# Every second remainder of the experts' input rows: from VectorE to GpSimd, between the row fetches it issues

## The chip, the cores and the metric

The kernel runs on one core of a Trainium2 chip. The time is device microseconds of one launch. The core's engines work in parallel and meet at semaphores: TensorE (PE in the rows, its weight loads PEld), VectorE (DVE), ScalarE (ACT), GpSimd (POOL) and the sequencer that issues most DMAs (SP). Before the change three launches took 3458.99, 3461.03 and 3462.54 us, a median of 3461.03 us.

## What is computed

One step of a one-layer encoder for 1152 tokens (1024 prompt tokens and 8 x 16 sample tokens), 1024 wide: two recurrent mixers, an output projection, a layer of 16384 single-neuron experts (PEER), a gated input embedding, a last norm. The change touches the experts alone:

```
s   = einsum(q, keys)                       # two halves of 128 subkeys, top 16 of each
cs, ci = top_k(sv[first] + sv[second], 16)  # 16 of 16384 experts per token and head
g   = softmax(cs)
act = gelu(einsum('thkd,td->thk', U[eidx], x))
out = einsum('thk,thkd->td', g * act, V[eidx])
```

## The kernel before, in words

The nine token tiles of 128 are split. For six tiles (768 tokens, `TD`) the kernel is dense: it multiplies x by all of U, 128 experts (one "block") at a time, 128 blocks (`NK`), and builds a weight for each expert by one-hot products. For the other three tiles (`GT`) it gathers: GpSimd fetches the chosen row of U for each of 128 tokens (`ga.fetch`, one indirect DMA of 128 x 1024 floats), 384 fetches in all (`PICKS`), into a ring of six buffers (`RING`), and VectorE takes the dot product of row and token (`dot`). Both run in the same function, `experts`, so that the engines fill each other's gaps.

A product in full fp32 is made of three passes: each matrix is split into a rounded part "hi" and a remainder "lo", and TensorE adds hi x hi, hi x lo and lo x hi (`three_passes`, L260 to L262). For block b the steps are:

- SP loads the rows of U into `raw` (four buffers).
- VectorE turns them into `ut` (`turn`, L1505). There is one `ut`, so the turn of block b waits until the remainder of block b - 1 is done (`lo_done`).
- ScalarE rounds `ut` to `uhi` (`hi`, L1418), once TensorE is through with block b - 2 (two buffers of `uhi` and `ulo`).
- VectorE subtracts: `ulo` = `ut` - `uhi` (`lo`, L1510).
- TensorE multiplies (`product`): two halves of 24 matmuls; ScalarE applies gelu (L1424) and stores.

VectorE's order is written by hand: `turn`, then some work of another kind (`beside`), then `lo`. What stands beside defines five stages. In blocks 2 to 7 it is the choice of experts for the gathered tiles. In blocks 8 to 13 it is up to six dots a block (`DOTS_FIRST`). In blocks 14 to 61 it is three dots and, in a cycle of eight blocks, the choice of experts for one dense tile (`dense_picks`). In blocks 62 to 109 it is three dots and the one-hots (L1637, L1639) that TensorE multiplies (L1763, L1764) between the halves of `product`, in a cycle of four blocks. In blocks 110 to 125 it is four dots. Each dot (L1645) frees one ring buffer, and GpSimd's next fetch waits for that, strictly in order:

```
for m in range(PICKS):
    if m >= RING:
        e.wait_ge(ga.dotted, m - RING + 1)
    ga.fetch(nc, P.a["peer_u"][0], m, ring[m % RING], fetched[m % RING])
```

After the experts, `expert_outputs` does the same with V, and `input_embedding` ends the program.

Of the kernel before, what the change touches and what calls it, by code (L numbers as in the profile page):

```python
# [20 lines left out]
F32 = mybir.dt.float32  # L21
# [4 lines left out]
ALU = mybir.AluOpType  # L26
# [15 lines left out]
NK = 128  # L42
NN, NW = 3, T // 3
GT = 3
# [1167 lines left out]
PICKS = GT * PH * K  # L1212
# [58 lines left out]
RING = 6  # L1271
DOTS_SUB = 6
DOTS_FIRST = (0, 0, 0, 0, 0, 0, 2, 6, 6, 6, 6, 6)
# [6 lines left out]
def experts(P, xhi, xlo, plain, ga, sv, si_of, region, act_dram, w_dram, after):  # L1280
# [6 lines left out]
    nc = P.nc  # L1287
    u_v = P.a["peer_u"][0].rearrange("(e x j) d -> x e j d", e=4, j=NK)
    with ExitStack() as ctx:
        def sb(n, shape, d=F32):  # L1290
            return ctx.enter_context(nc.sbuf_tensor(f"ea_{n}", shape, d))
# [4 lines left out]
        ut = sb("ut", [128, 4, QC, 32])  # L1296
        uhi, ulo = sb("uhi", [128, 2, KC, 128], F32R), sb("ulo", [128, 2, KC, 128], F32R)
# [20 lines left out]
        ring = [P.h[:, GT + r] for r in range(RING)]  # L1318
# [6 lines left out]
        fetched = [s(f"fetched{r}") for r in range(RING)]  # L1325
        u_t, hi_done, lo_done, summed, gelued = map(s, ("u_t", "hi", "lo", "summed", "gelued"))
# [5 lines left out]
        W0 = GT + ND * Q_DENSE  # L1332
        T_STEP = 4
        Q_W = NSUB // 2
# [3 lines left out]
        DOTS_A, DOTS_W = ND * PER_A, NSUB * DOTS_SUB  # L1338
        DOTS_F = sum(DOTS_FIRST)
        DOTS_REST = (PICKS - DOTS_F - DOTS_A - DOTS_W) // (4 * Q_REST)  # L1340
        assert DOTS_F + DOTS_A + DOTS_W + DOTS_REST * 4 * Q_REST == PICKS and sum(DOTS_BATCH) == DOTS_SUB
        assert PER_A % RING == 0 and PER_W % RING == 0 and len(DOTS_STEP) == 4 * Q_DENSE

        def at_block(q, r):

            return q + r // 4, r % 4

        def chunks(x):

            return x.rearrange("p c (e x) -> p e c x", x=32)  # L1350
# [5 lines left out]
        with nc.Block() as block:  # L1356
            @block.gpsimd
            def _(e):
                nc.gpsimd.iota(iota_u, [[1, NK]], base=0, channel_multiplier=0).then_inc(made, 1)
                e.wait_ge(made, 1)  # L1360
                nc.gpsimd.tensor_copy(iota[:], iota_u.rearrange("p (n a) -> p n a", a=1)
                                      .broadcast_to([128, NK, PAIR])).then_inc(made, 1)
                nc.gpsimd.tensor_copy(places16[:], iota_u[:, 0:K].rearrange("p (k a) -> p k a", a=1)
                                      .broadcast_to([128, K, QUAD])).then_inc(made, 1)
                e.wait_ge(made, 3)
                e.wait_ge(ga.chosen, GT)
                e.wait_ge(ga.h_out, 16)

                for m in range(PICKS):
                    if m >= RING:  # L1370
                        e.wait_ge(ga.dotted, m - RING + 1)
                    ga.fetch(nc, P.a["peer_u"][0], m, ring[m % RING], fetched[m % RING])

            @block.sync
            def _(e):
# [11 lines left out]
                def quad(q):  # L1387
                    for r in range(4):
                        load(*at_block(q, r + 5))
# [21 lines left out]
            def _(e):  # L1411
# [32 lines left out]
                def quad(q, after_hi=lambda r: None):  # L1444
                    for r in range(4):
                        hi(*at_block(q, r + 2))
                        after_hi(r)
                        for n in range(ND_N):
                            gelu(*at_block(q, r + 1), n)
                        store(*at_block(q, r + 1))  # L1450
# [45 lines left out]
            def _(e):  # L1496
# [9 lines left out]
                                        raw[:, r].rearrange("p e d -> p (e d)")).then_inc(u_t, 1)  # L1506

                def lo(q, r):
                    e.wait_ge(hi_done, q * 4 + r + 1)
                    nc.vector.tensor_tensor(chunks(ulo[:, r % 2]), ut[:], chunks(uhi[:, r % 2]).bitcast(F32),  # L1510
                                            ALU.subtract).then_inc(lo_done, 1)

                def split(q, r, beside=lambda: None):
                    turn(q, r)
                    beside()
                    lo(q, r)
# [137 lines left out]
                def dots(n, per, first, start, counts):  # L1654

                    m = start
                    for _ in range(counts):
                        dot(first + m, (first + m) % RING, n * (per // RING) + (first + m) // RING, acc[:, m:m + 1])
                        m += 1
                    return m  # L1660
# [25 lines left out]
                def dense_picks(o, i, more):  # L1686
                    e.wait_ge(ga.dots_ready, i + 1)
                    e.wait_ge(picks_done, i + 1)
                    steps = {0: lambda: next_sums(o, i + GT), 2: lambda: subkey(o, 0), 3: lambda: subkey(o, 1),
                             4: lambda: softmax(o, i + GT).then_inc(rows_ready, 1)}  # L1690
                    if more:
                        steps[6] = lambda: best_sums(o, i + (GT + 1))
                    steps[7] = lambda: rest_of_g(i)
                    start = 0
                    for r in range(4 * Q_DENSE):
                        turn(*at_block(i * Q_DENSE + GT, r + 2))
                        if r in steps:
                            steps[r]()
                        start = dots(i, PER_A, DOTS_F, start, DOTS_STEP[r])
                        lo(*at_block(i * Q_DENSE + GT, r + 2))  # L1700
                    keep_dots(i, PER_A, DOTS_F)
# [7 lines left out]
                with e.Fori(0, Q_W) as i:  # L1709
                    m = 0  # L1710
                    e.wait_ge(ga.dots_ready, i + (ND + 1))
                    for v in range(2):
                        n = i * 2 + v
                        v_.tensor_copy(cur[:, v].rearrange("p c x t -> p x c t"),
                                       picks[:, :, bass.ds(n * SUB, SUB)].rearrange("p x (c t) -> p x c t", t=BATCH)
                                       ).then_inc(cur_ready, 1)
                        e.wait_ge(cur_ready, n + 1)
                        for u in range(2):
                            after_next = at_block(i + W0, 2 * v + u + 2)
                            turn(*after_next)  # L1720
                            for c in range(2 * u, 2 * u + 2):
                                one_hots(i, v, c)
                                m = dots(i, PER_W, DOTS_F + DOTS_A, m, DOTS_BATCH[c])
                                if c == 2 * u:
                                    lo(*after_next)
                    keep_dots(i, PER_W, DOTS_F + DOTS_A)
                m = DOTS_F + DOTS_A + DOTS_W
# [571 lines left out]
def build(nc, a, out):  # L2299
    assert TG == NW  # L2300
    with ExitStack() as ctx:
# [25 lines left out]
        with nc.sbuf_tensor("region", [128, REGION], F32) as region, ExitStack() as held:  # L2327
            loads = OutputLoads(P, ctx, region, w_dram, act_dram)
            ga = Gathered(P, held)
            with ExitStack() as c:  # L2330
                sb = lambda n, shape, d: c.enter_context(nc.sbuf_tensor(n, shape, d))
                rest_hi, rest_lo = sb("rest_hi", [128, KC, TD], F32R), sb("rest_lo", [128, KC, TD], F32R)
                plain = sb("plain", [128, GT, D], F32)
                early = ExitStack()
                first_x = early.enter_context(nc.sbuf_tensor("first_x", [128, 2, KC, TG], F32R))
                xhi, xlo = (first_x[:, 0], rest_hi), (first_x[:, 1], rest_lo)
                words = NT * HP * K
                sv = region[:, 0:words].rearrange("p (t n k) -> p t n k", n=HP, k=K)

                def si_of(r):  # L2340
                    return r[:, words:2 * words].bitcast(U32).rearrange("p (t n k) -> p t n k", n=HP, k=K)

                keys = RouteLoads(P, c)
                norm_transpose(P, "ffn", a["g_ffn"][0], xhi, xlo, blocks=True, beside=keys.first, plain=plain)
                gathered_sums = PH * K * GT
                of_gathered = lambda x: x.rearrange("p (t h k) -> p t h k", h=PH, k=K)
                ga.best = of_gathered(region[:, 7168:7168 + gathered_sums])
                ga.at = of_gathered(region[:, 7168 + gathered_sums:7168 + 2 * gathered_sums].bitcast(U32))
                cand = region[:, 2 * words:2 * words + GT * CANDS].rearrange("p (t c) -> p t c", c=CANDS)
                route_scores(P, xhi, xlo, sv, si_of(region), ga.best, ga.at, cand, keys)  # L2350
                keys.free()
                early.close()
                experts(P, rest_hi, rest_lo, plain, ga, sv, si_of, region, act_dram, w_dram, loads)
            expert_outputs(P, ga, loads)
# [27 lines left out]
```

## Time and profile before

| what | us |
|---|---|
| median of three launches | 3461.03 |
| the profiled launch, its own time | 3458.74 |
| its span, first to last instruction | 3457.0 |
| TensorE busy / VectorE busy / GpSimd busy | 3180.8 / 2677.3 / 1018.7 |
| from the first `lo` of the experts to the last (L1510) | 997.2 to 2213.3 |

The experts' first half, the stretch that the change touches, takes a good third of the span. The page's share of busy time is a mean over all stages; what counts for a change here are the busy times of single stretches and the rows that say which engine was waited for. Matmuls overlap, so a busy TensorE need not be at its best pitch: the number of matmuls in a stretch tells more.

### The profile page before, as it was taken

The numbers are of one execution on the slowest core, as the hardware profiler recorded it, in microseconds if no ns is written. First come the engines' busy times: TensorE is split into PE (matmuls) and PEld (weight loads), VectorE is DVE, ScalarE is ACT, GpSimd is POOL, SyncE is SP. The second block draws the span as 40 slices with busy tenths as digits, with TensorE's granted clock in tenths as the row PEclk, the third lists the DMA queues.
The fourth block names the chain that finished last, engine by engine and source line by source line (L and its number), as shares of the span: only waits on it lengthen the run. The fifth ranks groups of instructions, "written<-read, shape, count | busy, mean of one in ns | idle before, by whom it ended". The sixth has DMA issues, their size and how long they took to land. (4 is left out here: it accounts for less than half of the span.)

```text
span 3457.0 us, 51017 instructions
## 1 busy us (share of the span) xinstructions
PE 3180.8 (92%) x17340; PEld 2876.4 (83%) x17340; DVE 2677.3 (77%) x4843; ACT 1088.0 (31%) x1429; POOL 1018.7 (29%) x812
## 2 busy tenths in 40 slices
PE   7999566979968999999999999799999999999988
PEld 7999345779968999999999999788888888888877
DVE  3000685268888999999999997589999999999954
ACT  3221564121122232235555552222222222222242
POOL 0000000011105555553444446333333343333300
PEclk9999677989989999999999999999999999999999
DMA  3222321011148999999999999799999999999821
GB/s 118 90 90 72 124 83 63 20 29 34 35 116 288 289 288 284 289 297 321 325 322 325 325 326 349 285 351 351 355 365 340 353 365 345 354 361 340 308 90 55
DMA packets 407550, 822.90 MB, mean 238 GB/s; under 512 B 40736, under 2 KB 257712, under 8 KB 400048
## 3 DMA queue, kind: packets, MB, share of 16 engines
q0 software_dynamic: 110592, 402.70, 34.8%
q1 hardware_dynamic: 274992, 318.60, 29.4%
q10 hardware_dynamic: 21888, 100.67, 7.4%
q8 instruction: 35, 0.57, 0.1%
q14 instruction: 43, 0.35, 0.0%
HBM read 696.74 MB, written 125.12 MB: 238 GB/s over the span
## 5 line engine op out<-in xcount | busy, mean ns | idle before, releaser
L1232 POOL DMA_INDIRECT h<-in_peer_u,ga_rows x384 | 567.5, 1478 | 632.1 <-DVE ea_acc L1645 458.1
L260 PE MATMUL ea_pa<-rest_hi,ea_uhi 128*128 128x384 f32 x2048 | 699.1, 341 | 53.2 <-DVE ea_ulo L1510 51.0
L262 PE MATMUL ea_pa<-rest_hi,ea_ulo 128*128 128x384 f32 x2048 | 688.2, 336 | 0.0
L261 PE MATMUL ea_pa<-rest_lo,ea_uhi 128*128 128x384 f32 x2048 | 687.8, 336 | 0.0
L1232 POOL DMA_INDIRECT eo_ring<-in_peer_v,ga_rows x384 | 406.4, 1058 | 685.0 <-DVE h L1941 627.5
L1941 DVE SCALAR_TENSOR_TENSOR h<-eo_ring,eo_share,h 128x1024 f32<-128x1024 f32 x384 | 490.5, 1278 | 0.2 <-DMA eo_ring<-in_peer_v,ga_rows 0.2
L1645 DVE CUSTOM_DVE_ANT_0 h<-h,plain 128x1024 f32<-128x1024 f32 x384 | 454.6, 1217 | 33.4 <-DMA h<-in_peer_u,ga_rows 33.3
L260 PEld LDWEIGHTS ea_pa<-rest_hi,ea_uhi 128*128 128x128 f32 x2048 | 387.1, 189 | 61.3 <-DVE ea_ulo L1510 27.6
L261 PEld LDWEIGHTS ea_pa<-rest_lo,ea_uhi 128*128 128x128 f32 x2048 | 387.4, 189 | 0.0
L262 PEld LDWEIGHTS ea_pa<-rest_hi,ea_ulo 128*128 128x128 f32 x2048 | 386.9, 189 | 0.0
L1877 ACT ACTIVATE eo_phi<-eo_prod 128x512 fp32r<-128x512 f32 x192 | 121.6, 633 | 777.7 <-DVE eo_prod L1915 733.1
L260 PE MATMUL eo_held<-eo_vhi,eo_phi 128*128 128x512 f32 x768 | 300.1, 391 | 21.4 <-DVE eo_vlo L1906 21.4
L1424 ACT ACTIVATE ea_stage<-ea_pa 128x384 f32<-128x384 f32 x256 | 126.0, 492 | 599.7 <-PE ea_pa L262 598.8
L261 PE MATMUL eo_held<-eo_vlo,eo_phi 128*128 128x512 f32 x768 | 299.9, 390 | 0.0
L262 PE MATMUL eo_held<-eo_vhi,eo_plo 128*128 128x512 f32 x768 | 299.7, 390 | 0.0
L260 PE MATMUL eo_part<-eo_vhi,eo_phi 128*128 128x512 f32 x768 | 298.8, 389 | 0.0
L261 PE MATMUL eo_part<-eo_vlo,eo_phi 128*128 128x512 f32 x768 | 298.8, 389 | 0.0
L262 PE MATMUL eo_part<-eo_vhi,eo_plo 128*128 128x512 f32 x768 | 298.8, 389 | 0.0
L430 DVE TENSOR_TENSOR win_lo<-win_raw,win_hi 128x1024 fp32r<-128x1024 f32 x24 | 29.4, 1226 | 241.9 <-ACT win_hi L403 241.6
L1906 DVE TENSOR_TENSOR eo_vlo<-region,eo_vhi 128x1024 fp32r<-128x1024 f32 x128 | 156.7, 1224 | 74.4 <-ACT eo_vhi L1872 74.3
L1442 ACT ACTIVATE region<-ea_pw 128x512 f32<-128x512 f32 x192 | 202.2, 1166 | 37.0 <-PE ea_pw L1764 37.0
L1106 POOL TENSOR_TENSOR rs_wlo<-rs_raw,rs_whi 128x1024 fp32r<-128x1024 f32 x16 | 37.9, 2371 | 554.2 <-ACT rs_whi L1078 554.2
(328 smaller groups left out, 6132.7 us busy)
## 6 DMA issues: line engine op xcount, KB each, us to landing
ea_raw<-in_peer_u SPq DMA_DIRECT2D x512, 128.0 KB, 6.8
region<-in_peer_v SPq DMA_DIRECT2D x128, 512.0 KB, 11.2
act_scratch<-ea_stage ACTq DMA_DIRECT2D x128, 384.0 KB, 6.6
w_scratch<-region ACTq DMA_DIRECT2D x24, 2048.0 KB, 9.8
region<-w_scratch SPq DMA_DIRECT2D x16, 1536.0 KB, 12.6
region<-act_scratch SPq DMA_DIRECT2D x16, 1536.0 KB, 16.8
eo_wt<-w_scratch SPq DMA_DIRECT2D x16, 1536.0 KB, 14.1
eo_at<-act_scratch SPq DMA_DIRECT2D x16, 1536.0 KB, 18.0
```

The lines of the kernel that those rows point to most:

```text
L260: nc.tensor.matmul(out, w[0], x[0], start=first, stop=False)
L261: nc.tensor.matmul(out, w[0], x[1], start=False, stop=False)
L262: return nc.tensor.matmul(out, w[1], x[0], start=False, stop=last)
L430: nc.vector.tensor_tensor(wlo[:, u], raw[:, u], whi[:, u].bitcast(F32), ALU.subtract).then_inc(lo_done, 1)
L1106: nc.gpsimd.tensor_tensor(wlo[:, u], raw[:, u], whi[:, u].bitcast(F32), ALU.subtract).then_inc(lo_done, 1)
L1232: nc.gpsimd.indirect_dma_start(out=dst, out_offset=None, in_=table, in_offset=bass.IndirectOffsetOnAxis(ap=self.rows[:, m % GT, m // GT:m ...
L1424: nc.scalar.activation(stage[:, u, n * ND_W:(n + 1) * ND_W], pa[:, u, n, 0:ND_W], ACT.Gelu_apprx_tanh).then_inc(gelued, 1)
L1442: nc.scalar.activation(dst, pw[:, q % 2], ACT.Copy, scale=1.0 / G_SCALE).then_inc(w_ready, 1)
L1645: v_.tensor_tensor_reduce(out=ring[r], in0=ring[r], in1=plain[:, m % GT], scale=1.0, scalar=0.0, op0=ALU.mult, op1=ALU.add, accum_out=dst) ...
L1877: nc.scalar.activation(phi[:, t % 3], prod[:, t % 3], ACT.Copy).then_inc(phi_done, 1)
L1906: v.tensor_tensor(vlo[:, u, jj], raw[:, jj % 2], vhi[:, u, jj].bitcast(F32), ALU.subtract).then_inc(vlo_done, 1)
L1941: v.scalar_tensor_tensor(out=h_t, in0=ring[:, m % RING], scalar=share[:, m:m + 1], in1=h_t, op0=ALU.mult, op1=ALU.add).then_inc(gathered, 1)
```

## The change

GpSimd makes the remainder of every odd block, VectorE that of every even block. `lo_done` still counts the blocks in order. GpSimd makes the remainders of blocks 1, 3, 5 and 7 before its first fetch (`CHOSEN` is 8). From block 9 on it issues, before each remainder, the fetches whose ring buffers are free by then: those up to `dots_until(b) + RING`, where `dots_until(b)` is the number of dots that VectorE does ahead of block b's place.

```diff
+        def dots_until(b):
+
+            j = b - 2
+            if j < 4 * GT:
+                return sum(DOTS_FIRST[:max(j, 0)])
+            if j < 4 * W0:
+                return DOTS_F + 3 * (j - 4 * GT)
+            if j < 4 * (W0 + Q_W):
+                return DOTS_F + DOTS_A + 3 * (j - 4 * W0)
+            return min(DOTS_F + DOTS_A + DOTS_W + DOTS_REST * (j - 4 * (W0 + Q_W)), PICKS)
...
+                def lo(b):
+                    u = b % 2
+                    e.wait_ge(hi_done, b + 1)
+                    nc.gpsimd.tensor_tensor(chunks(ulo[:, u]), ut[:], chunks(uhi[:, u]).bitcast(F32),
+                                            ALU.subtract).then_inc(lo_done, 1)
...
+                for b in range(1, CHOSEN, 2):
+                    lo(b)
                 e.wait_ge(ga.chosen, GT)
                 e.wait_ge(ga.h_out, 16)
-
-                for m in range(PICKS):
-                    if m >= RING:
-                        e.wait_ge(ga.dotted, m - RING + 1)
-                    ga.fetch(nc, P.a["peer_u"][0], m, ring[m % RING], fetched[m % RING])
+                ahead = 0
+                for b in range(CHOSEN, NK):
+                    if b % 2 == 1:
+                        until = min(dots_until(b) + RING, PICKS)
+                        fetches(ahead, until)
+                        ahead = until
+                        lo(b)
+                fetches(ahead, PICKS)
...
                 def lo(q, r):
+                    if r % 2 == 1:
+                        return
                     e.wait_ge(hi_done, q * 4 + r + 1)
```

GpSimd in the experts before: after three small constants (`ea_rows`, `ea_iota`, `ea_places`) all 384 fetches of rows of U stand in one row.

```order
L1059 UNCONDITIONAL_BRANCH
L1357 UNCONDITIONAL_BRANCH
L1359 IOTA ea_rows 128x128
L1361 CAST ea_iota<-ea_rows 128x256
L1363 CAST ea_places<-ea_rows 128x64
L1232 DMA h<-in_peer_u,ga_rows 128x1024 x384
L1356 UNCONDITIONAL_BRANCH
```

GpSimd at the same place now (lines 13 further down, `lo` is L1383), up to the first of the dense stage's groups of six fetches.

```order
L1372 IOTA ea_rows 128x128
L1374 CAST ea_iota<-ea_rows 128x256
L1376 CAST ea_places<-ea_rows 128x64
L1383 TENSOR_TENSOR ea_ulo<-ea_ut,ea_uhi 128x4x8x32 x4
L1232 DMA h<-in_peer_u,ga_rows 128x1024 x8
L1383 TENSOR_TENSOR ea_ulo<-ea_ut,ea_uhi 128x4x8x32
L1232 DMA h<-in_peer_u,ga_rows 128x1024 x12
L1383 TENSOR_TENSOR ea_ulo<-ea_ut,ea_uhi 128x4x8x32
L1232 DMA h<-in_peer_u,ga_rows 128x1024 x12
L1383 TENSOR_TENSOR ea_ulo<-ea_ut,ea_uhi 128x4x8x32
L1232 DMA h<-in_peer_u,ga_rows 128x1024 x9
```

The fetches are now cut into groups with one subtraction between two groups; in the dense and one-hot stages a group has six fetches, in the last stage eight. There are 64 subtractions in all.

VectorE in the one-hot stage before, an odd block: the turn, one-hots and two dots (the two rows named ISA with `h`, each with its accumulator row), the remainder, and the next one-hots.

```order
L1505 STREAM_TRANSPOSE ea_ut<-ea_raw 128x1024
L1633 ISA
L1634 REGISTER_ALU
L1637 TENSOR_TENSOR ea_hot<-ea_iota,ea_cur 128x2048
L1639 TENSOR_TENSOR ea_hot<-ea_hot,ea_cur 128x2048
L1645 ISA h,ea_acc<-h,plain 128x1024
L1645 ISA ea_acc 128x1
L1644 ISA
L1645 ISA h,ea_acc<-h,plain 128x1024
L1645 ISA ea_acc 128x1
L1510 TENSOR_TENSOR ea_ulo<-ea_ut,ea_uhi 128x4x8x32
L1633 ISA
```

VectorE in the same odd block now.

```order
L1536 STREAM_TRANSPOSE ea_ut<-ea_raw 128x1024
L1666 ISA
L1667 REGISTER_ALU
L1670 TENSOR_TENSOR ea_hot<-ea_iota,ea_cur 128x2048
L1672 TENSOR_TENSOR ea_hot<-ea_hot,ea_cur 128x2048
L1678 ISA h,ea_acc<-h,plain 128x1024
L1678 ISA ea_acc 128x1
L1677 ISA
L1678 ISA h,ea_acc<-h,plain 128x1024
L1678 ISA ea_acc 128x1
L1666 ISA
L1667 REGISTER_ALU
```

The remainder is gone from between the second dot and the next one-hots; nothing else moved on VectorE.

## Rows read from the trace of the kernel before

**Rows 1.** Stretches of 32 us: us busy (count) by engine, clock, DMA share, GB/s.
```profile
core 0: us, PE busy (x) PEld busy (x) DVE busy (x) ACT busy (x) POOL busy (x), PEclk, DMA share, GB/s
1068.00:1100.00 32.00, 26.57 (x142) 25.94 (x142) 26.48 (x40) 5.63 (x8) 23.42 (x18) 0.95 1.05 347
1388.00:1420.00 32.00, 31.06 (x178) 30.43 (x177) 31.19 (x89) 8.19 (x14) 17.48 (x11) 1.00 0.93 280
1516.00:1548.00 32.00, 32.00 (x198) 31.81 (x197) 26.05 (x37) 9.41 (x16) 15.98 (x13) 1.00 1.05 330
1740.00:1772.00 32.00, 30.44 (x234) 29.02 (x232) 31.05 (x38) 18.26 (x21) 13.79 (x9) 1.00 1.01 347
2124.00:2156.00 32.00, 32.00 (x186) 32.00 (x186) 27.10 (x37) 7.72 (x12) 21.34 (x16) 1.00 1.04 354
```

**Rows 2.** Waits, whole span: who waited for whom, us in total, times, longest.
```profile
PE ea_pa L260 <- DVE ea_ulo L1510: 51.0, 22, 26.2
DVE h L1645 <- DMA h<-in_peer_u,ga_rows: 33.3, 44, 3.7
PE ea_pw L1763 <- DVE ea_hot L1639: 15.7, 31, 0.6
```

**Rows 3.** Timeline of VectorE, blocks 20, 23 and 28: start, us, line, operation.
```profile
1186.38 1.22 DVE L1510 TENSOR_TENSOR ea_ulo<-ea_ut,ea_uhi 128x1024 fp32r<-128x1024 f32 x1
...
1209.67 1.22 DVE L1510 TENSOR_TENSOR ea_ulo<-ea_ut,ea_uhi 128x1024 fp32r<-128x1024 f32 x1
1210.93 1.25 DVE L1505 STREAM_TRANSPOSE ea_ut<-ea_raw 128x1024 f32<-128x1024 f32 x1
...
1255.76 1.22 DVE L1510 TENSOR_TENSOR ea_ulo<-ea_ut,ea_uhi 128x1024 fp32r<-128x1024 f32 x1
```

**Rows 4.** Timeline of VectorE in the one-hot stage, blocks 72 to 76.
```profile
1653.44 1.22 DVE L1645 CUSTOM_DVE_ANT_0 h<-h,plain 128x1024 f32<-128x1024 f32 x1
...
1654.59 1.22 DVE L1510 TENSOR_TENSOR ea_ulo<-ea_ut,ea_uhi 128x1024 fp32r<-128x1024 f32 x1
1655.73 1.22 DVE L1637 TENSOR_TENSOR ea_hot<-ea_iota,ea_cur 128x2048 f16<-128x2048 f16 x1
...
1659.27 1.24 DVE L1505 STREAM_TRANSPOSE ea_ut<-ea_raw 128x1024 f32<-128x1024 f32 x1
...
1687.26 1.22 DVE L1510 TENSOR_TENSOR ea_ulo<-ea_ut,ea_uhi 128x1024 fp32r<-128x1024 f32 x1
...
1698.20 1.22 DVE L1510 TENSOR_TENSOR ea_ulo<-ea_ut,ea_uhi 128x1024 fp32r<-128x1024 f32 x1
```

**Rows 5.** Timeline of TensorE at the same place, one half of a product.
```profile
1658.35 0.23 PE L1763 MATMUL ea_pw<-ea_hot 128*128 128x128 f16 x1 [0.47 <-DVE ea_hot L1639]
...
1659.25 0.42 PE L260 MATMUL ea_pa<-rest_hi,ea_uhi 128*128 128x384 f32 x1
1659.51 0.34 PE L261 MATMUL ea_pa<-rest_lo,ea_uhi 128*128 128x384 f32 x1
...
1663.32 0.34 PE L262 MATMUL ea_pa<-rest_hi,ea_ulo 128*128 128x384 f32 x1
...
1664.41 0.42 PE L260 MATMUL ea_pa<-rest_hi,ea_uhi 128*128 128x384 f32 x1
```

**Rows 6.** Timeline of GpSimd at the same place: four fetches.
```profile
1653.80 1.68 POOL L1232 DMA_INDIRECT h<-in_peer_u,ga_rows  x1 [4.18 <-DVE ea_acc L1645]
1655.78 1.98 POOL L1232 DMA_INDIRECT h<-in_peer_u,ga_rows  x1 [0.30 <-issue]
1659.62 0.94 POOL L1232 DMA_INDIRECT h<-in_peer_u,ga_rows  x1 [1.86 <-DVE ea_acc L1645]
...
1687.97 1.32 POOL L1232 DMA_INDIRECT h<-in_peer_u,ga_rows  x1 [5.23 <-DVE ea_acc L1645]
```

**Rows 7.** Timeline of ScalarE at the same place: rounding of block 73.
```profile
1660.87 1.10 ACT L1418 ACTIVATE ea_uhi<-ea_ut 128x1024 fp32r<-128x1024 f32 x1
```

**Rows 8.** GpSimd's only subtractions, while scores are ranked: ns min/median/max, first and last start.
```profile
L1106 POOL TENSOR_TENSOR rs_wlo<-rs_raw,rs_whi x16: 2343/2371/2382, 720.5 to 940.0; 128x1024 fp32r<-128x1024 f32 x16
```

More of the change, by code:

```diff
@@ L1342, in experts @@
         assert PER_A % RING == 0 and PER_W % RING == 0 and len(DOTS_STEP) == 4 * Q_DENSE
+        CHOSEN = 2 * GT + 2
         def at_block(q, r):
             return q + r // 4, r % 4
+        def dots_until(b):
[7 more added lines that the diff above has]
+            return min(DOTS_F + DOTS_A + DOTS_W + DOTS_REST * (j - 4 * (W0 + Q_W)), PICKS)
         def chunks(x):
@@ L1365, in _, with fetches @@
                 e.wait_ge(made, 3)
+                def lo(b):
[3 more added lines that the diff above has]
+                                            ALU.subtract).then_inc(lo_done, 1)
+                def fetches(start, end):
+                    for m in range(start, end):
+                        if m >= RING:
+                            e.wait_ge(ga.dotted, m - RING + 1)
+                        ga.fetch(nc, P.a["peer_u"][0], m, ring[m % RING], fetched[m % RING])
+                for b in range(1, CHOSEN, 2):
+                    lo(b)
                 e.wait_ge(ga.chosen, GT)
                 e.wait_ge(ga.h_out, 16)
-                for m in range(PICKS):
-                    if m >= RING:
-                        e.wait_ge(ga.dotted, m - RING + 1)
-                    ga.fetch(nc, P.a["peer_u"][0], m, ring[m % RING], fetched[m % RING])
+                ahead = 0
[6 more added lines that the diff above has]
+                fetches(ahead, PICKS)
             @block.sync
```

## The prediction

> **What bounds the kernel now.** I read the busy time by stretches first, then the waits, then the timelines of VectorE, TensorE and GpSimd side by side in one cycle.
>
> The stretches [rows 1] show where VectorE sets the pace. In the dense stage (1388 us) and in the one-hot stage (1740 us) it is busy 31.19 and 31.05 of 32 us. TensorE is busy too, but its count gives it away: 178 matmuls of the large kind fit into a dense stretch, against 186 in the last stage (2124 us), where VectorE has 4.9 us to spare. So TensorE waits a little, again and again. The waits agree [rows 2]: TensorE waits for VectorE's remainder and for its one-hots. Of the 51.0 us on the remainder 26.2 are one wait, before the first block. The clock is fully granted in these stretches.
>
> How much is there to win? Dense stage: eight blocks take 1255.76 - 1186.38 = 69.38 us [rows 3]. TensorE's own pitch is (1663.32 - 1659.51) / 22 = 0.173 us a matmul [rows 5], so 8 x 48 matmuls take 66.5 us, with three transposes about 67.0. One-hot stage: four blocks take 1698.20 - 1654.59 = 43.61 us [rows 4]. A half product with its one-hot matmuls takes 1664.41 - 1659.25 = 5.16 us where nothing is waited for [rows 5], eight of them 41.3. TensorE's slack is 2.4 us in eight blocks and 2.3 us in four.
>
> **The change part by part.** *Removed:* 64 subtractions on VectorE. One takes 1.22 us [rows 3] but overlaps its neighbours: the next instruction starts 1655.73 - 1654.59 = 1.14 us after it among one-hots [rows 4], and the next turn 1210.93 - 1209.67 = 1.26 us after it in the dense stage [rows 3]. I use 1.14 and 1.25.
>
> *Added:* 64 subtractions on GpSimd. Its only ones before, of as many elements, take 2.37 us [rows 8]; nothing with two inputs runs on VectorE beside those that I looked at, so they show the price without a neighbour.
>
> *The neighbour* decides. Look at GpSimd's fetches beside VectorE's work [rows 4, 6]. The fetch at 1659.62 starts beside a turn, which reads one tensor, and takes 0.94 us. The one at 1653.80 starts beside a dot and ends at 1655.48; the dot ends at 1653.44 + 1.22 = 1654.66, that is 0.82 us earlier. The one at 1655.78 starts beside a one-hot and ends 0.81 us after it (1657.76 and 1656.95). The one at 1687.97 starts beside a remainder and ends 0.81 us after it (1689.29 and 1688.48). So when VectorE reads two tensors from SBUF, GpSimd's read waits until that instruction ends, and then gets in. A free fetch has 0.94 - 0.81 = 0.13 us before that point.
>
> The Trainium skill, page "SBUF — State Buffer", section "Who interferes with whom", says so of any VectorE instruction with two SBUF inputs and any GpSimd instruction that reads SBUF, and says it both ways: whoever starts first holds the shared interface for its whole instruction and the other stands still. The fetches show one direction; no row here shows VectorE waiting for GpSimd. By that rule in full, with 2.37 us held each time, the sum below would have 24 x 1.12 + 24 x 1.23 = 56.4 us where I put 50.2.
>
> Now the place. GpSimd's remainder of odd block b can start when ScalarE's rounding is done, 1660.87 + 1.10 - 1659.27 = 2.7 us after the turn's start [rows 4, 7]. From there on VectorE runs dots, one-hots and choices, nearly all with two inputs. Its next one-input work, the turn of b + 1, waits for this very remainder, since `ut` has one buffer. So the two can't lie side by side at all: in an odd block VectorE's own work beside the turn and GpSimd's subtraction follow each other, in whichever order. VectorE gives up 2.37 - 0.13 = 2.24 us for the 1.14 or 1.25 it saves: it loses 1.10 us per odd block in the one-hot stage and 0.99 us in the dense stage and before it.
>
> Bounds for that one number, per odd block. Below: if GpSimd reads freely beside VectorE, VectorE gains 1.14 to 1.25. Above: if GpSimd gets in only once VectorE has run dry, it is 2.37 and an issue gap of 0.30 [rows 6], a loss of 1.53 or 1.42. The form that GpSimd reads is 4x8x32, not 1024 in a row; no row shows GpSimd with it. I take the loss because the fetch rows are the nearest to it.
>
> Where it counts: VectorE is the bound from block 1 to 109.
> - Blocks 1, 3, 5, 7 and 15 to 53 (odd): 24 x 0.99 = 23.8 us.
> - Blocks 55 to 61: nothing. No dense tile is left to choose for, VectorE idles 6 us around 1532 [rows 1] and hides 4 x 0.99. If that cover were gone it would cost 4.
> - Blocks 63 to 109: 24 odd ones x 1.10 = 26.4 us.
> - Blocks 9, 11, 13: VectorE also waits for fetches here (33.3 us in all with the last stage [rows 2]), at a DMA share of 1.05 [rows 1]. GpSimd's wait for the rounding and its subtraction stand in the queue ahead of the next fetches, so part of the loss hides in waits and part makes new ones: 0 to 12 us, I take 3.
> - Blocks 111 to 125: TensorE is the bound. VectorE hides its part (4.9 idle of 32 us). GpSimd issues 16 fetches in 32 us, 21.34 us busy and 16 gaps of 0.30 [rows 1, 6]: 13.1 us in two blocks of 16.6. With a wait of about 2 us for the rounding and a subtraction of 2.4 to 3.5 us it needs 17.5 to 18.6, and the ring of six has little reserve at four dots a block. Up to 8 x 2 = 16 us, 0 if the slack holds: I take 5.
>
> In the stages with three dots a block the held fetches cost nothing: each is needed six dots, two blocks, later.
>
> Sum: 23.8 + 26.4 + 3 + 5 = 58.2 us on the profiled launch's 3458.7 (span 3457.0 and 1.7 around it), 3516.9. The median of the launches stands 2.3 us above the profiled one: 3519 us. The forecast's own range: half the loss gives 3490; all upper ends, 24 x 1.42 + 24 x 1.53 + 12 + 16 = 99, give 3560; I put 3490 to 3555.
>
> **The rivals.**
>
> *A. No conflict: faster.* GpSimd's tensor read goes beside VectorE's, and only the fetch's read of its row numbers waits. Then VectorE's cycle falls to 69.38 - 4 x 1.25 = 64.4 and 43.61 - 2 x 1.14 = 41.3 us, and TensorE bounds: five dense cycles (the sixth has no wait to lose) x 2.4 + 11 one-hot cycles x 2.3 + about 2 before = 39 us, less the 5 of the last stage: 3461 - 34 = 3427 us. For it: the savings are real and TensorE has just this slack. Against it: three fetches of three kinds that all wait to 0.01 us for the end of a two-input instruction. It decides if the subtraction holds VectorE for less than 1.14 us.
>
> *B. Near balance.* The two share the reads more finely, and VectorE loses about what it saves: 48 blocks at -0.1 to 0.3 us, -5 to 14, and 0 to 5 in the last stage: 3456 to 3480 us. For it: GpSimd took its reads at the seam between two VectorE instructions without moving the next one. Against it: those are 128 numbers, here it is two tensors of 1024 per partition.
>
> *C. GpSimd's subtraction is much longer in the 4x8x32 form.* At twice 2.37 us everything above grows by 48 x 2.37 = 114 us: 3633 us. It passes the forecast's range from about 3.1 us. Against it: VectorE takes the same 1.22 us for it as its other subtractions of 1024.
>
> **How the numbers follow.** Forecast 0.73, A 0.14, B 0.08, C 0.05. The time is the forecast's, 3519 us. A measurement of this kernel can tell about 0.2%, 7 us, from no change. Faster by more: A, 0.14. Within: the lower part of B, 0.05. Slower: the rest, 0.81. The range runs from B's lower end to a little above the forecast's own, 3452 to 3568: it leaves out A, nearly all of C and a small part of the forecast, about 2 in 10.
>
> **What would show it.** Right: GpSimd's subtractions longer than 2.37 us in the trace by the rest of a VectorE instruction, and beside each a dot or one-hot that starts some 2 us late or takes over 3 us; eight dense blocks near 73.3 us and four one-hot blocks near 45.8; fewer matmuls per stretch than 178 and 234. Wrong: dots and one-hots that keep their 1.22 us through a GpSimd subtraction, cycles near 67 and 41.5 us, TensorE waiting for nothing. If only the end is off, VectorE's waits on fetches, 33.3 us before, show whether the held fetches were priced wrongly.

## The result, and the profile after

The changed kernel takes 3524.48 us (median of four launches, 3522.81 to 3525.24) against 3460.76 us (four launches, 3458.99 to 3462.54): slower, at a ratio of 1.0186, 95% interval 1.0173 to 1.0199. The profiled launch took 3522.81 us with a span of 3521.0, which is 64.0 us more than the span of before.

Where the 64 us arise is read from the starts of one and the same instruction, VectorE's remainder of blocks 0, 8, 14, 62, 110 and 126, all even, in both traces. The stage lengths are their differences.

| stretch | before, us | after, us | longer by | predicted |
|---|---|---|---|---|
| start to block 0 | 997.16 | 996.19 | -1.0 | 0 |
| block 0 to 8 | 69.21 | 72.22 | +3.0 | 4 x 0.99 = 4.0 |
| 8 to 14, up to six dots a block | 68.08 | 74.38 | +6.3 | 3 |
| 14 to 62, dense choices | 410.67 | 433.38 | +22.7 | 20 x 0.99 = 19.8 |
| 62 to 110, one-hots | 523.26 | 547.84 | +24.6 | 26.4 |
| 110 to 126, four dots a block | 136.62 | 145.36 | +8.7 | 5 |
| the rest of the program | 1252.0 | 1251.6 | -0.4 | 0 |

Single profiles stray in two of these stretches. The four runs below that alter the dense stage alone differ from before by 0.1 to 2.2 us between blocks 8 and 13 and by -1.6 to +1.5 us between blocks 110 and 126; differences of that size there show nothing.

The stretches of after come first, those that answer to [rows 1] (columns as there).

```profile
core 0: us, PE busy (x) PEld busy (x) DVE busy (x) ACT busy (x) POOL busy (x), PEclk, DMA share, GB/s
1388.00:1420.00 32.00, 28.39 (x164) 27.81 (x163) 31.32 (x80) 7.01 (x13) 19.14 (x12) 1.00 0.91 271
1740.00:1772.00 32.00, 29.86 (x231) 28.61 (x228) 31.09 (x35) 17.75 (x20) 16.34 (x10) 1.00 0.97 324
2188.00:2220.00 32.00, 29.61 (x169) 28.98 (x168) 25.80 (x34) 6.64 (x10) 25.02 (x18) 1.00 1.04 329
1068.00:1100.00 32.00, 21.83 (x106) 21.53 (x107) 24.87 (x34) 5.14 (x7) 22.89 (x16) 0.80 0.98 334
```

VectorE is as busy as before in the dense and the one-hot stage (31.32 and 31.09 of 32 us) although it makes half as many remainders: it finishes less in the same time (80 and 35 instructions against 89 and 38), and TensorE gets 164 and 231 matmuls in place of 178 and 234. The last two rows show TensorE starved where dots are dense; the clock is full in the one at 2188 us, and 0.80 in the one at 1068 us.

The waits over the whole span, which answer to [rows 2]:

```profile
PE ea_pa L260 <- DVE ea_ulo L1543: 77.3, 19, 26.3
DVE h L1678 <- DMA h<-in_peer_u,ga_rows: 44.2, 33, 4.4
PE ea_pw L1796 <- DVE ea_hot L1672: 42.1, 57, 1.1
```

All three grew, from 51.0, 33.3 and 15.7 us. The growth of 26.4 us on the one-hots stands in the very stage that lost 24.6 us. What makes one-hots late is in the next three fences: VectorE's timeline (a piece of the dense stage, then of the one-hot stage, answering to [rows 3, 4]), GpSimd's at the one-hot place (answering to [rows 6]), and all of GpSimd's subtractions, with ns min/median/max and first and last start.

```profile
1271.15 1.22 DVE L1543 TENSOR_TENSOR ea_ulo<-ea_ut,ea_uhi 128x1024 fp32r<-128x1024 f32 x1
...
1344.83 1.22 DVE L1543 TENSOR_TENSOR ea_ulo<-ea_ut,ea_uhi 128x1024 fp32r<-128x1024 f32 x1
...
1690.12 1.22 DVE L1543 TENSOR_TENSOR ea_ulo<-ea_ut,ea_uhi 128x1024 fp32r<-128x1024 f32 x1
...
1694.80 1.24 DVE L1536 STREAM_TRANSPOSE ea_ut<-ea_raw 128x1024 f32<-128x1024 f32 x1
1695.96 1.18 DVE L1670 TENSOR_TENSOR ea_hot<-ea_iota,ea_cur 128x2048 f16<-128x2048 f16 x1
1697.18 1.22 DVE L1672 TENSOR_TENSOR ea_hot<-ea_hot,ea_cur 128x2048 f16<-128x2048 f16 x1
1698.32 3.41 DVE L1678 CUSTOM_DVE_ANT_0 h<-h,plain 128x1024 f32<-128x1024 f32 x1
1701.66 1.22 DVE L1678 CUSTOM_DVE_ANT_0 h<-h,plain 128x1024 f32<-128x1024 f32 x1
...
1735.84 1.22 DVE L1543 TENSOR_TENSOR ea_ulo<-ea_ut,ea_uhi 128x1024 fp32r<-128x1024 f32 x1
```

```profile
1695.15 0.94 POOL L1232 DMA_INDIRECT h<-in_peer_u,ga_rows  x1 [1.86 <-DVE ea_acc L1678]
1697.58 3.07 POOL L1383 TENSOR_TENSOR ea_ulo<-ea_ut,ea_uhi 128x1024 fp32r<-128x1024 f32 x1 [1.48 <-ACT ea_uhi L1449]
1702.01 1.70 POOL L1232 DMA_INDIRECT h<-in_peer_u,ga_rows  x1 [1.37 <-DVE ea_acc L1678]
```

```profile
L1383 POOL TENSOR_TENSOR ea_ulo<-ea_ut,ea_uhi x64: 2368/3082/3456, 1000.0 to 2277.7; 128x1024 fp32r<-128x1024 f32 x64
```

Read the second and the third together. GpSimd's subtraction starts at 1697.58, inside a one-hot that ends at 1697.18 + 1.22 = 1698.40, and ends at 1700.65, 2.25 us behind the one-hot. The dot begins at 1698.32 and is through only at 1701.73: 3.41 us instead of 1.22, that is 2.19 more, and it ends 1.08 us after GpSimd is done. So each stood still for the other, once. The cycles are 1344.83 - 1271.15 = 73.68 us for eight dense blocks (69.38 before, so 4.30 / 4 = 1.08 per odd block) and 1735.84 - 1690.12 = 45.72 us for four one-hot blocks (43.61 before, 2.11 / 2 = 1.06 per odd block). All 24 subtractions of blocks 63 to 109 hold a dot in this way, each for 3.41 us.

TensorE's clock is no rival for these two stages. From block 62 to 110 the granted clock is 1.00 in both traces. In the dense stage its mean is 0.98 (1.00 before), but of the five cycles of eight blocks from block 16 on the one in which it never falls to the lower level, 1.2 GHz, takes 73.70 us, like the four in which it does (73.35 to 73.75).

In the two stages with the dots packed, VectorE's timeline has a second kind of loss, the idle time in brackets in front of a dot:

```profile
1073.17 3.41 DVE L1678 CUSTOM_DVE_ANT_0 h<-h,plain 128x1024 f32<-128x1024 f32 x1
...
1088.17 1.23 DVE L1678 CUSTOM_DVE_ANT_0 h<-h,plain 128x1024 f32<-128x1024 f32 x1 [3.87 <-DMA h<-in_peer_u,ga_rows]
...
2203.83 3.41 DVE L1678 CUSTOM_DVE_ANT_0 h<-h,plain 128x1024 f32<-128x1024 f32 x1
...
2216.36 1.23 DVE L1678 CUSTOM_DVE_ANT_0 h<-h,plain 128x1024 f32<-128x1024 f32 x1 [2.48 <-DMA h<-in_peer_u,ga_rows]
```

The row of that last dot is the one fetched at 2208.38 (fetches and dots go in the same order). GpSimd's timeline shows what held it back:

```profile
2200.28 0.94 POOL L1232 DMA_INDIRECT h<-in_peer_u,ga_rows  x1 [0.30 <-issue]
2202.83 3.33 POOL L1383 TENSOR_TENSOR ea_ulo<-ea_ut,ea_uhi 128x1024 fp32r<-128x1024 f32 x1 [1.61 <-ACT ea_uhi L1449]
2206.31 1.77 POOL L1232 DMA_INDIRECT h<-in_peer_u,ga_rows  x1
2208.38 0.94 POOL L1232 DMA_INDIRECT h<-in_peer_u,ga_rows  x1 [0.30 <-issue]
```

Between the end of one fetch (2201.22) and the end of the next (2208.08), which stands ahead of that row's, pass 6.86 us: 1.61 of waiting for ScalarE's rounding, 3.33 of subtraction, the gaps, and a fetch lengthened by the dot that had been held and now runs beside it.

### The profile page after: what moved, and what is told of

Same layout as the page of the kernel before. It is cut to its first block and busy times, and to the rows that moved or that the text cites. A ratio compares the mean times of both kernels' runs of the same rounds, so it can differ in the third digit from the quotient of the medians.

```text
span 3521.0 us, 51018 instructions
## 1 busy us (share of the span) xinstructions
PE 3193.7 (91%) x17340; PEld 2889.3 (82%) x17340; DVE 2729.9 (78%) x4779; ACT 1086.2 (31%) x1429; POOL 1179.0 (33%) x876
## 5 line engine op out<-in xcount | busy, mean ns | idle before, releaser
L1232 POOL DMA_INDIRECT h<-in_peer_u,ga_rows x384 | 527.7, 1374 | 415.7 <-DVE ea_acc L1678 324.1
L1678 DVE CUSTOM_DVE_ANT_0 h<-h,plain 128x1024 f32<-128x1024 f32 x384 | 566.3, 1509 | 44.5 <-DMA h<-in_peer_u,ga_rows 44.2
L1455 ACT ACTIVATE ea_stage<-ea_pa 128x384 f32<-128x384 f32 x256 | 125.8, 491 | 610.6 <-PE ea_pa L262 610.5
L1383 POOL TENSOR_TENSOR ea_ulo<-ea_ut,ea_uhi 128x1024 fp32r<-128x1024 f32 x64 | 198.7, 3105 | 148.3 <-ACT ea_uhi L1449 148.3
```

The costliest lines, as they stand in the source:

```text
L1232: nc.gpsimd.indirect_dma_start(out=dst, out_offset=None, in_=table, in_offset=bass.IndirectOffsetOnAxis(ap=self.rows[:, m % GT, m // GT:m ...
L1383: nc.gpsimd.tensor_tensor(chunks(ulo[:, u]), ut[:], chunks(uhi[:, u]).bitcast(F32), ALU.subtract).then_inc(lo_done, 1)
L1455: nc.scalar.activation(stage[:, u, n * ND_W:(n + 1) * ND_W], pa[:, u, n, 0:ND_W], ACT.Gelu_apprx_tanh).then_inc(gelued, 1)
L1678: v_.tensor_tensor_reduce(out=ring[r], in0=ring[r], in1=plain[:, m % GT], scale=1.0, scalar=0.0, op0=ALU.mult, op1=ALU.add, accum_out=dst) ...
```

## The experiments

The theory: VectorE and GpSimd exclude each other while VectorE works on two SBUF tensors and GpSimd reads SBUF, so a moved subtraction costs VectorE nearly its GpSimd length. The main rivals: it is the place in GpSimd's queue (held fetches), or the chain turn, rounding, remainder, turn that became longer. All runs are compared with launches of the kernel before on the same chip: the spare subtraction, the memsets and the two runs called "other neighbours" with 22 launches (median 3460.99), the other four with 23 (3460.54).

**A subtraction that nothing waits for.** VectorE keeps all 128 remainders. At the 64 places GpSimd subtracts one plain x tile from another into a spare buffer (as fp16), in the 4x8x32 form. If the longer chain of the remainder were the cause, this would cost little.

```diff
-                    nc.gpsimd.tensor_tensor(chunks(ulo[:, u]), ut[:], chunks(uhi[:, u]).bitcast(F32),
-                                            ALU.subtract).then_inc(lo_done, 1)
+                    nc.gpsimd.tensor_tensor(chunks(spare), plain[:, 0]..., chunks(plain[:, 1]...),
+                                            ALU.subtract).then_inc(spared, 1)
```

> VectorE keeps all 128 remainders. GpSimd makes, at the 64 places of the change (after the rounding of each odd block, between the same groups of fetches), a subtraction of two other 128x1024 tensors into a spare buffer that nobody reads. Theory (two SBUF inputs on VectorE and a GpSimd read exclude each other): VectorE saves nothing and stands still about 2.2 us per odd block: 48 x 2.2 = 106 us where it is the bound, some 3 in blocks 55 to 61, 10 in blocks 9 to 13, 9 in the last stage: about 3588 us (3560 to 3600). Rival (the loss comes from VectorE's waits for GpSimd's remainder and from the held fetches): nothing waits for this subtraction but the fetches behind it: 3461 to 3476 us.

Measured: 3587.27 us (3582.06 to 3587.64), ratio 1.0360 [1.0344, 1.0376]. GpSimd, then VectorE at the same place:

```profile
1715.54 3.08 POOL L1390 TENSOR_TENSOR region<-plain 128x1024 f16<-128x1024 f32 x1 [1.48 <-ACT ea_uhi L1457]
```

```profile
1716.29 3.41 DVE L1684 CUSTOM_DVE_ANT_0 h<-h,plain 128x1024 f32<-128x1024 f32 x1
```

The same 3.41 us dot. The stages 14 to 62 and 62 to 110 are 52.2 and 51.8 us longer, 52.2 / 24 = 2.18 and 2.16 us per odd block. So the loss needs no longer chain of the remainder, and what GpSimd takes from VectorE is measured by itself: 2.17 us. The 1.14 or 1.25 us that the real change saves leave 1.03 and 0.92; measured were 1.06 and 1.08.

**The same stop in the queue, without a read.** As above, but GpSimd fills the spare buffer with zeros, four times, for about as long.

```diff
+                    for _ in range(4):
+                        nc.gpsimd.memset(region[:, 8192:8704], 0.0).then_inc(spared, 1)
```

> As the run with the extra subtraction, but GpSimd writes zeros into the spare buffer instead (four memsets of 128x512 a place, each after the last), reading nothing from SBUF. Theory (only GpSimd's reads exclude VectorE): dots and one-hots keep 1.22 us, and only held fetches cost: 3461 to 3476 us. Rival (any work of GpSimd in SBUF stops VectorE): 48 x about 2 us more: about 3557 us.

Measured: 3469.11 us (3466.02 to 3474.16), ratio 1.0026 [1.0016, 1.0035]. GpSimd, then VectorE beside it, then all dots of the kernel as one group (busy us, mean ns, idle before):

```profile
1663.61 2.27 POOL L1390 MEMSET region<- 128x512 f32 x4 [1.47 <-ACT ea_uhi L1455]
1666.04 1.51 POOL L1232 DMA_INDIRECT h<-in_peer_u,ga_rows  x1 [0.16 <-issue]
```

```profile
1664.37 1.22 DVE L1682 CUSTOM_DVE_ANT_0 h<-h,plain 128x1024 f32<-128x1024 f32 x1
```

```profile
L1682 DVE CUSTOM_DVE_ANT_0 h<-h,plain 128x1024 f32<-128x1024 f32 x384 | 454.8, 1217 | 42.7 <-DMA h<-in_peer_u,ga_rows 42.7
```

GpSimd is busy for 2.27 us right across a dot, and the dot keeps its 1.22. The stages 14 to 62 and 62 to 110 are +0.2 and -0.1 us: no loss where the fetches have room. All of it stands in the two stages of packed dots, +2.6 (8 to 14, hardly more than single profiles stray there) and +8.7 us (110 to 126), where VectorE waits for rows, 42.7 us in all against 33.3 [rows 2]. So it takes a read to hold VectorE, and the held fetches are a second cost, priced here alone: 8.7 us in the last stage, as many as the change itself lost there.

**One tensor read.** GpSimd copies one 128x1024 tensor to the spare buffer, in place of subtracting two.

```diff
+                    nc.gpsimd.tensor_copy(chunks(spare), plain[:, 0]...).then_inc(spared, 1)
```

> As the run with the extra subtraction, but GpSimd copies one 128x1024 tensor to the spare buffer (as fp16): one SBUF input instead of two. Theory (any GpSimd read of SBUF excludes a two-input VectorE instruction): each copy holds VectorE for nearly its whole length; at an estimated 1.3 us (from the 0.40 us of a 128x256 cast on GpSimd) 48 x 1.2 = 58 us and 12 for held fetches: 3530 us (3505 to 3545). Rival (only a GpSimd instruction with two inputs stops VectorE): as with the memsets, 3469 us.

Measured: 3510.67 us (3507.97 to 3516.95), ratio 1.0146 [1.0131, 1.0161]. The copies (ns min/median/max), then one of them and the dot beside it:

```profile
L1390 POOL CAST region<-plain x64: 1036/1790/2107, 1001.3 to 2265.2; 128x1024 f16<-128x1024 f32 x64
```

```profile
1713.74 1.74 POOL L1390 CAST region<-plain 128x1024 f16<-128x1024 f32 x1 [1.47 <-ACT ea_uhi L1456]
```

```profile
1714.51 2.06 DVE L1683 CUSTOM_DVE_ANT_0 h<-h,plain 128x1024 f32<-128x1024 f32 x1
```

One read holds as well: the dot takes 0.84 us more, and per odd block it costs 18.2 / 24 = 0.76 and 19.9 / 24 = 0.83 us. The expectation of 3530 was too high because it put the free copy at 1.3 us; it takes 1.04. In both cases VectorE loses GpSimd's free duration less about 0.2 us (2.37 and 2.19, 1.04 and 0.84).

The same trace shows that VectorE's own instruction need not have two inputs. Here GpSimd's copy starts just ahead of a small COPY on VectorE, which reads one tensor:

```profile
1036.32 1.04 POOL L1390 CAST region<-plain 128x1024 f16<-128x1024 f32 x1 [14.54 <-ACT ea_uhi L1456]
```

```profile
1036.33 1.13 DVE L1655 COPY ga_weight<-ea_rows 128x128 f32<-128x128 f32 x1
```

The COPY takes 1.13 us; the other two of its kind take 0.26. In the run with the spare subtraction a one-input CAST on VectorE (at 1023.52) takes 1.54 us in place of 0.65 in the same way. The theory as stated, two inputs on VectorE, is therefore too narrow: COPY and CAST belong to it too.

**The last stage back on VectorE.** The changed kernel, but GpSimd stops making remainders at block 110.

```diff
-                for b in range(CHOSEN, NK):
+                for b in range(CHOSEN, 4 * (W0 + Q_W) + 2):
```

> The changed kernel with the remainders from block 110 on back on VectorE. Theory: the last stage loses by held fetches alone, 8.7 us in the profile, so it goes back to 3516 us (3512 to 3519). Rival (the last stage hides its part and the loss there comes from the stage ahead of it): 3524 us as before.

Measured: 3515.05 us (3511.66 to 3516.21), ratio 1.0156 [1.0141, 1.0171]. The stage 110 to 126 is 1.3 us shorter than before (no more than single profiles stray there) in place of 8.7 longer; the stages ahead of it keep their losses (+22.8 and +24.7).

**Other neighbours: dots.** Only 12 remainders go to GpSimd, two in each cycle of the dense stage, in steps 1 and 5, where VectorE has nothing but dots between the turn and the remainder's place.

```diff
+        POOL_STEPS = (1, 5)
+        POOL_BLOCKS = [4 * GT + 2 + 8 * i + r for i in range(ND) for r in POOL_STEPS]
...
-                    if b % 2 == 1:
+                    if b in POOL_BLOCKS:
```

> The same number of remainders on GpSimd in the same stage, but those of steps 1 and 5, where VectorE has nothing but dots beside them (two inputs). Theory: each costs about 1.07 us as in the change, the last cycle's two are hidden: 10 x 1.07 = 11 us slower, 3472 us (3466 to 3476). Rival (the place does not matter): the same time as the run with steps 0 and 6.

Measured: 3471.23 us (3469.36 to 3474.95), ratio 1.0031 [1.0018, 1.0043]. The stage 14 to 62 is 11.2 us longer, 0.93 per moved remainder, not far from the 1.08 of the full change. But only half of the pieces lose in the way that was expected. GpSimd in blocks 23 (step 1) and 27 (step 5), then VectorE:

```profile
1210.78 3.33 POOL L1385 TENSOR_TENSOR ea_ulo<-ea_ut,ea_uhi 128x1024 fp32r<-128x1024 f32 x1 [0.40 <-ACT ea_uhi L1449]
...
1246.34 2.39 POOL L1385 TENSOR_TENSOR ea_ulo<-ea_ut,ea_uhi 128x1024 fp32r<-128x1024 f32 x1 [2.51 <-ACT ea_uhi L1449]
```

```profile
1211.79 3.41 DVE L1678 CUSTOM_DVE_ANT_0 h<-h,plain 128x1024 f32<-128x1024 f32 x1
...
1248.76 1.25 DVE L1536 STREAM_TRANSPOSE ea_ut<-ea_raw 128x1024 f32<-128x1024 f32 x1 [2.29 <-POOL ea_ulo L1385]
```

In step 1 the subtraction holds a dot, 3.41 us as in the change. In step 5 it starts when VectorE's three dots are done, takes its free length, and holds nothing; VectorE then stands idle for 2.29 us, because its next turn needs this remainder. So a late remainder costs by the chain too, about as much as a held dot, and this run alone does not tell the two apart. It does tell that the place matters: the next run moves as many and loses nothing.

**Other neighbours: a search for maxima.** The same with `POOL_STEPS = (0, 6)`, where the hand-written order has MAX8, FIND_INDEX8 and MATCH_REPLACE8 behind the turn, which read one tensor.

```diff
-        POOL_STEPS = (1, 5)
+        POOL_STEPS = (0, 6)
```

> GpSimd makes 12 remainders only, in the dense stage: those of steps 0 and 6 of each cycle of eight blocks, where VectorE looks for maxima (MAX8, FIND_INDEX8, MATCH_REPLACE8: one tensor read) right after the turn. All others stay on VectorE. Theory: the subtraction lies beside one-input work, VectorE saves 1.25 us twice a cycle, and TensorE's slack of 2.4 us is used up: five cycles x 2.4 = 12 us faster, 3449 us (3446 to 3456). Rival (a remainder on GpSimd costs by its hand-over, whatever is beside it): about 11 x 1.07 = 12 us slower, 3473 us.

Measured: 3459.76 us (3454.77 to 3465.29), ratio 0.9998 [0.9989, 1.0007]. The expectation of 3449 missed: neither gain nor loss. GpSimd, then VectorE, in blocks 28 and 30:

```profile
1252.50 2.40 POOL L1385 TENSOR_TENSOR ea_ulo<-ea_ut,ea_uhi 128x1024 fp32r<-128x1024 f32 x1 [5.32 <-ACT ea_uhi L1449]
...
1269.41 2.73 POOL L1385 TENSOR_TENSOR ea_ulo<-ea_ut,ea_uhi 128x1024 fp32r<-128x1024 f32 x1 [3.14 <-ACT ea_uhi L1449]
```

```profile
1248.21 1.51 DVE L1580 MAX8 ea_best<-region 128x8 f32<-128x112 f32 x8 [0.15 <-DVE region L1557]
...
1254.04 1.95 DVE L1678 CUSTOM_DVE_ANT_0 h<-h,plain 128x1024 f32<-128x1024 f32 x1
...
1264.57 1.25 DVE L1536 STREAM_TRANSPOSE ea_ut<-ea_raw 128x1024 f32<-128x1024 f32 x1 [0.28 <-DVE ga_dots L1697]
1265.74 1.47 DVE L1592 MAX8 ea_best<-region 128x8 f32<-128x112 f32 x8
...
1269.92 2.36 DVE L1607 SCALAR_TENSOR_TENSOR ea_ab<-ea_shifts 128x128 f16<-128x128 uint32 x1
```

The subtraction of block 30 starts 1269.41 - 1264.57 = 4.8 us after the turn, not 2.7 as in the one-hot stage, because the rounding waits for TensorE to leave block b - 2. ScalarE's timeline shows it: the rounding (L1449) comes behind the gelu of that block (L1455), which waited 3.67 us for TensorE.

```profile
1266.81 0.49 ACT L1455 ACTIVATE ea_stage<-ea_pa 128x384 f32<-128x384 f32 x1 [3.67 <-PE ea_pa L262]
...
1268.27 1.06 ACT L1449 ACTIVATE ea_uhi<-ea_ut 128x1024 fp32r<-128x1024 f32 x1 [0.97 <-ACT ea_stage L1455]
```

By then the search is over or nearly over, and the subtraction meets the two-input work behind it: a dot that takes 1.95 us (block 28), and a small operation that takes 2.36 where the least of its kind takes 0.29 (block 30). These two holds, 0.73 and 2.07 us, less two remainders of 1.25 saved make +0.30 us a cycle; the cycles of the dense stage take 69.7 us, 0.3 more than the 69.4 before. The place in the program was right, the place in time was not.

**The same, with the search at the right time.** In steps 0 and 6 VectorE does its three dots first and the search after.

```diff
+                        if r in (0, 6):
+                            start = dots(i, PER_A, DOTS_F, start, DOTS_STEP[r])
...
                             steps[r]()
-                        start = dots(i, PER_A, DOTS_F, start, DOTS_STEP[r])
-                        lo(*at_block(i * Q_DENSE + GT, r + 2))
+                        if r not in (0, 6):
+                            start = dots(i, PER_A, DOTS_F, start, DOTS_STEP[r])
+                        lo(*at_block(i * Q_DENSE + GT, r + 2), r in POOL_STEPS)
```

> As the run with GpSimd's remainders in steps 0 and 6 of the dense stage, but in these two steps VectorE does its three dots first and then looks for maxima. In that run the rounding, which waits for TensorE, came 5 to 7 us after the turn, so that GpSimd met the two-input work behind the maxima. Theory: now the maxima lie at 4.6 to 8.2 us (step 0) and 6.6 to 12.4 us (step 6) after the turn's start and GpSimd's subtraction at 4.8 to 7.2 and 7.3 to 9.7, nothing stands still, VectorE saves 1.25 us twice a cycle, TensorE's slack of 2.4 us a cycle goes: 12 us faster in five cycles, 3449 us (3446 to 3456). Rival (GpSimd's remainder costs by its hand-over): no faster than the earlier run, 3460 us or more.

Measured: 3455.10 us (3451.29 to 3463.64), ratio 0.9986 [0.9977, 0.9995], faster than both kernels, by 5.4 us against the one before. That is the slow end of the expected 3446 to 3456; the next run shows where most of the missing 6 us went. GpSimd, then VectorE:

```profile
1251.81 2.40 POOL L1385 TENSOR_TENSOR ea_ulo<-ea_ut,ea_uhi 128x1024 fp32r<-128x1024 f32 x1 [5.33 <-ACT ea_uhi L1449]
...
1268.68 2.41 POOL L1385 TENSOR_TENSOR ea_ulo<-ea_ut,ea_uhi 128x1024 fp32r<-128x1024 f32 x1 [2.96 <-ACT ea_uhi L1449]
```

```profile
1251.76 1.51 DVE L1580 MAX8 ea_best<-region 128x8 f32<-128x112 f32 x8 [0.15 <-DVE region L1557]
...
1268.61 1.51 DVE L1592 MAX8 ea_best<-region 128x8 f32<-128x112 f32 x8
```

Beside eight MAX8 and the FIND_INDEX8 behind them the subtraction takes 2.40 us, nearly its free length, and VectorE's search is not held: the eight MAX8 of L1580 take 1.51 us here and in the run above, where no subtraction lies beside them, and those of L1592 1.51 against 1.47. Three of the twelve subtractions start inside the dot or the CAST ahead of the search and take 2.67 to 2.87 us. Five dense cycles fall to 67.2 to 68.4 us, close to the 67.0 at which TensorE would set the pace.

**What the order alone costs.** The kernel before with that order, all remainders on VectorE.

```diff
+                        if r in (0, 6):
+                            start = dots(i, PER_A, DOTS_F, start, DOTS_STEP[r])
```

> The kernel before with the dots ahead of the search for maxima in steps 0 and 6, all remainders on VectorE. Theory: VectorE does the same work in the same time, 3461 us (3458 to 3465). Rival (what the other run gains comes from the new order): the same time as that run.

Measured: 3465.46 us (3463.38 to 3468.56), ratio 1.0015 [1.0006, 1.0024]. The expected 3461 was 4 us too low: with the dots earlier, VectorE waits for rows in the dense stage, 4.5 us between 1140 and 1540 us (none there before).

```profile
DVE h L1645 <- DMA h<-in_peer_u,ga_rows: 4.5, 7, 1.3
```

So the twelve moved remainders are worth 3465.5 - 3455.1 = 10.4 us, 0.87 each, though the first of them, in block 14, still met dots, and the last, in block 60, lay beside nothing. Without each cycle's waits for rows, the five dense cycles from block 16 on take 69.5 to 69.6 us in this run and 66.9 to 67.3 in the one above: 2.4 us for two remainders, nearly all that VectorE saves.

## Why the prediction was right

*The neighbour.* Right, and it is the step that decides. GpSimd's subtraction ends 2.25 us after the one-hot beside it (predicted 2.24) and the dot behind takes 2.19 us more. That VectorE stands still for GpSimd had no row before; the traces after show it, the spare subtraction prices it at 2.17 us, and the memsets show that it takes a read. That only two-input work is held, as the prediction reads its rows, is too narrow: a COPY and a CAST of one input were held as well. In the changed kernel's trace neither is, so the sum does not suffer. The Trainium skill, page "SBUF — State Buffer", section "Who interferes with whom", says that a VectorE instruction with two SBUF inputs contends with a GpSimd instruction that reads SBUF and not with one that only writes. The runs agree on both halves: 3.41 us for the dot beside a subtraction, 1.22 beside memsets.

*The price per odd block.* 1.10 was predicted for the one-hot stage and 1.06 measured; 0.99 for the dense stage and 1.08 measured: a subtraction that goes away saved 2.17 - 1.08 = 1.09 us there, not the 1.25 put for it.

*Blocks 55 to 61 at nothing.* Largely right. At 1.08 these four would lose 4.3 us; from block 54 to 62 the kernel got 1.3 us slower, so VectorE's idle time hid about 3.0 of them.

*Blocks 9, 11, 13.* Mis-sized: 3 us predicted, 6.3 measured (6.1 in the run with the last stage back on VectorE). The memset run is 2.6 us longer here, which hardly exceeds what single profiles stray in this stretch, so the share of the held fetches is not shown. Three dots are held in these blocks, in a stage where the prediction hid part of the loss in waits; the spare subtraction, which holds them and saves nothing, costs 8.4 us here. TensorE waits longer for remainders and its granted clock was 0.80 in the 32 us from 1068 (0.95 before), so part of them ran at the lower level, 1.2 GHz. How the 6.3 us divide was not separated.

*The last stage.* Mis-sized: 5 us predicted, 8.7 measured, within the bounds of 0 to 16. The reason given, fetches held in GpSimd's queue, is the right one: memsets there cost the same 8.7 us without holding a dot, and with the remainders back on VectorE the loss is gone. That VectorE hides its own part there holds too, as far as single profiles tell: the loss is no larger than with memsets, and the spare subtractions, which hold dots of this stage as well, cost 10.5 us, 1.8 more.

*The rivals.* A, no conflict, fell with the first dot of 3.41 us. B, near balance, fell too: the dot waits for the whole subtraction, 2.19 of 2.37 us, and no finer share shows. C fell: in the 4x8x32 form the shortest subtraction takes 2368 ns, no more than the 2371 ns of [rows 8].

*The sum.* 58.2 us predicted, 64.0 measured in the span; 3519 against 3524.5 us. Of the 5.8 us, 3.3 are the blocks 9 to 13 and 3.7 the last stage; the other stages together come out 1.2 us lower than predicted. That these come so close is partly luck: the dense stage lost 2.9 us more than its sum had, blocks 0 to 8 lost 1.0 less and the one-hot stage 1.8 less.

## What to carry to other kernels

Before a two-input operation goes from VectorE to GpSimd, look at what VectorE runs in the microseconds in which it will really run: beside two-input work VectorE loses almost the whole GpSimd duration (2.2 us for the 1.1 saved here), beside the search for maxima nothing. One input is not enough to be safe: a COPY and a CAST were held too. When it will run is read from what releases it, not from its place in the program: a rounding that waited for TensorE moved it by 2 us or more and with that from the maxima to the two-input work behind them, or to the point where VectorE had run out of work and waited for it. And in an in-order queue that also issues fetches, the wait in front of the operation counts as much as the operation: 8.7 us in a stage with little reserve, nothing measurable where each row is needed two blocks later.

## What the runs showed of the hardware that was not expected

Of the first two the theory of their runs had the direction, but no row before showed them.

- Four GpSimd memsets of 128x512 (2.27 us) cost VectorE nothing measurable: its 384 dots kept a mean of 1217 ns.
- A GpSimd copy, one read of 128x1024 in 1.04 us, holds a dot for 0.84 us.
- MAX8 and FIND_INDEX8 run beside a GpSimd subtraction at 2.40 us for it, against 2.37 free, without being held.
- A one-input VectorE instruction can be held: a COPY of 128x128 took 1.13 us, 0.26 otherwise, behind a GpSimd copy, and a CAST to fp16 1.54, 0.65 otherwise, beside a GpSimd subtraction.
- The price does not scale with VectorE's instruction: one on 128x128 elements, 0.29 us otherwise, took 2.36 when it fell behind a GpSimd subtraction.
